# Two trunk layers on eight cores: bias factors built in the second pass, layer 1's first rows prepared beside the attention, finer pieces of work between the scores

## What was changed

Phase A: `ebias` is loaded through the context keys' staging buffer and its exponentials are taken in the second pass; they lie where the first pass's weights were, in two parts. The weights of the second pass are loaded one quarter after each of the first pass's groups 1 to 4. The convolution's steps lie a little denser. Phase B: the first keys, values and queries have buffers of their own, and their loads wait for TensorE's last step of the second pass; GpSimd no longer loads `ebias` ahead of the output weights. The output projection is cut into eight steps a tile, a modulation step into four; four modulation steps now lie in the context attention, and `W1L` and the rest come earlier. The first four rows of layer 1 (YL) are loaded after query tile 19, normalised before the last two output projections, and transposed and modulated between them. Buffers are laid out anew for this.

```diff
@@ order_a2
-            if (i > 1 or (i == 1 and w >= 9)) and g < NGRP and w % 3 != 2:
+            if (i > 1 or (i == 1 and w >= 9)) and g < NGRP and w % 4 != 3:
                 out.append(("CV", g))
...
-                    if ln[0][0] == "LW" and n == 3:
+                    if ln[0][0] == "LW" and n == 2:
                         break
...
+            if i >= 4 and g == NGRP and w > first_qm and (w - first_qm) % 3 == 1 and et < 8:
+                out.append(("ET", et))
+                et += 1
@@ out_steps
-        steps += [[("OP", n, 0)] + ([("FQ", n - 1), ("XR", n + 1)] if n > 0 else []), [("OP", n, 1), ("FIN", n)]]
+        steps += [[("OP", n, nn, part)] for nn in range(2) for part in range(4)]
+        if n > 0:
+            steps[-8] += [("FQ", n - 1), ("XR", n + 1)]
+        steps[-1].append(("FIN", n))
@@ order_b
-    ets = [[("ET", h)] for h in range(8)] + [[("XR", 0), ("XR", 1)]]
-    mods = sum([[[("MB", m)], []] for m in range(len(MODS1))], [])
+    mods = [[("MB", m, part)] for m in range(len(MODS1)) for part in range(4)]
...
-    out = spread(att_steps(0, 8), [[]] * 4 + ets + out_steps(0, 3))
-    out += spread(att_steps(8, 12), after_tiles(out_steps(3, 10), mods[:14], 1))
-    out += spread(att_steps(12, 16), after_tiles(out_steps(10, 14), mods[14:], 2))
+    out = spread(att_steps(0, 8), [[("XR", 0), ("XR", 1)]] + [[]] * 9 + out_steps(0, 3) + mods[:16])
+    out += spread(att_steps(8, 12), after_tiles(out_steps(3, 8), mods[16:], 4))
+    out += spread(att_steps(12, 16), after_tiles(out_steps(8, 13), w1, 1))
     out += [("RS",)]
-    out += spread(att_steps(16, 20), after_tiles(out_steps(14, 18), w1, 1))
+    out += spread(att_steps(16, 20), out_steps(13, 18)) + [("YL",)]
     out += spread(att_steps(20, 24), after_tiles(out_steps(18, 22), cw, 2))
     out += spread(att_steps(24, 25), out_steps(22, 23))
-    out += [("T2", 24)]
-    last = out_steps(23, 25)
-    out += last[0] + last[1] + [("CL",)]
-    for st in last[2:-1]:
-        out += st
-    out += [("CX", 0, jj) for jj in range(4)]
-    return out + last[-1] + [("FQ", 24)]
+    end = out_steps(23, 25)
+    a, b, c, d = (sum(end[i:i + 4], []) for i in range(0, 16, 4))
+    ct = [("CT", 0, p) for p in range(4)]
+    out += [("CX", 0, jj) for jj in range(4)] + a + b + [("T2", 24)] + ct[0:2] + c + ct[2:] + d + [("CL",)]
+    return out
@@ buffers
-    EB = [XY[:, i * 1664:(i + 1) * 1664] for i in range(2)]
+    EB = KV32[:].rearrange("p a b -> p (a b)")[:, 0:1664]
+    ETE = WAR[:, 0:8192].rearrange("p (h a b) -> p h a b", h=8, a=8)
+    ETI = WAR[:, 8192:13312].rearrange("p (h a b) -> p h a b", h=8, a=5)
+    KW = sb(eb, "KW", [8, 4, 128], BF16)
+    VW = sb(eb, "VW", [8, 8, 65], BF16)
+    QT = sb(eb, "QT", [4, 4, 128], BF16)
@@ SyncE
+            elif lab[0] == "ET":
+                h = lab[1]
+                if h == 0:
+                    for st in store_kv:
+                        sp.wait_ge(*st.total())
+                else:
+                    sp.wait_ge(*et_done.of(h - 1))
+                sp.dma_start(out=EB, in_=ebias[:, h * 1664:(h + 1) * 1664]).then_inc(*eb_in.landed(h))
-        sp.wait_ge(*cv_done.of(NGRP - 1))
+        sp.wait_ge(*mm_a.of(*last_a2(A2[-1])))
...
-            elif lab[0] == "CL":
-                sp.wait_ge(*av_mm.of(NT - 1, 3))
+            elif lab[0] == "YL":
+                sp.wait_ge(*pt_mul.of(9, 3))
                 for jj in range(4):
                     y0_load(sp, 0, jj)
+        sp.wait_ge(*av_mm.of(NT - 1, 3))
         for jj in range(4):
             y0_load(sp, 1, jj)
@@ GpSimd
-        pool.wait_ge(*mod0_mm.of("mod0"))
-        for g in range(4):
-            pool.dma_start(out=W0B[:, :, g * 512:(g + 1) * 512], in_=w0v[...]).then_inc(*w0b_in.landed(g))
+            if lab[0] == "U" and lab[2] == 0 and 1 <= lab[1] <= 4:
+                s = lab[1]
+                g = (3, 2, 0, 1)[s - 1]
...
+                pool.wait_ge(*u_done.of(gt_a(s, 0)))
+                pool.dma_start(out=W0B[:, :, g * 512:(g + 1) * 512], in_=w0v[...]).then_inc(*w0b_in.landed(g))
...
-        for h in range(2):
-            pool.dma_start(out=EB[h][:], in_=ebias[:, h * 1664:(h + 1) * 1664]).then_inc(*eb_in[h].landed(h))
         pool.dma_start(out=WO0[:], in_=w_out_0.rearrange("(k p) n -> p k n", p=128)).then_inc(*wo0_in.landed("WO0"))
...
+        for m in range(3):
+            mod1_load(m)
         for lab in ORDB:
@@ TensorE
-        pe.wait_ge(*phase_a_dve.of("end"))
+        for free in bank_a.left() + bank_v.left():
+            pe.wait_ge(*free)
...
-                for k in range(8):
+                for k in range(2 * part, 2 * part + 2):
                     mm = pe.matmul(ps[:, :], lhsT=z_tile(n, k), rhs=WO0[:, k, nn * 512:(nn + 1) * 512], ...)
+            elif kind == "CT":
+                transposed(0, lab[2])
@@ ScalarE
             elif kind == "ET":
                 h = lab[1]
                 if h == 0:
-                    act.wait_ge(*phase_a.of("end"))
-                act.wait_ge(*eb_in[h % 2].of(h))
-                act.activation(out=ET[:, h, :, :].rearrange("p a b -> p (a b)"), in_=EB[h % 2], func=AF.Exp).then_inc(*et_done.up(h))
+                    act.wait_ge(*cv_done.of(NGRP - 1))
+                act.wait_ge(*eb_in.of(h))
+                act.activation(out=ETI[:, h, :, :].rearrange("p a b -> p (a b)"), in_=EB[:, 0:640], func=AF.Exp)
+                act.activation(out=ETE[:, h, :, :].rearrange("p a b -> p (a b)"), in_=EB[:, 640:1664], func=AF.Exp).then_inc(*et_done.up(h))
```

More of the change, by code:

```diff
@@ L44, in total @@
     def total(self):
-        return self.handle, self.base + max(self.at.values())
+        return self.handle, self.base + max(self.at.values(), default=1)
 class Banks:
@@ L63, in frees, with left @@
         self.free[self.at.get(group, 0)] = (sig.handle, sig.base + sig.n + 1)
+    def left(self):
+        return [self.free[k] for k in range(self.n - len(self.tiles), self.n) if k in self.free]
     def vacant(self):
@@ L160, in order_a2 @@
         m += 1
+    while et < 8:
+        out.append(("ET", et))
+        et += 1
     out += ln
@@ L251, in after_tiles @@
     out = []
-    for i, st in enumerate(steps):
-        out += [st] + extra[i * each:(i + 1) * each]
+    for i in range(0, len(steps), 4):
+        out += steps[i:i + 4] + extra[i // 4 * each:(i // 4 + 1) * each]
     return out
@@ L440, in build_program @@
     SQ = [sb(ea, f"SQ{i}", [512], BF16) for i in range(2)]
-    KV32 = [sb(ea, f"KV32{i}", [512]) for i in range(4)]
+    KV32 = sb(ea, "KV32", [4, 512])
+    EB = KV32[:].rearrange("p a b -> p (a b)")[:, 0:1664]
     QKT = [sb(ea, f"QKT{i}", [4, 4, 128], BF16) for i in range(3)]
@@ L562, in build_program @@
     qg_in = [later(f"qg_in{i}", o) for i, o in enumerate(x_in)]
+    gb_in = [later(f"gb_in{i}", o) for i, o in enumerate(tp_in[0:4])]
     kv_in = [later(f"kv_in{i}", o) for i, o in enumerate(uw_in + store_h + store_u[0:2])]
@@ L681, in sp_program @@
             load_keys(j)
+        sp.wait_ge(*phase_a_dve.of("end"))
+        for n in range(4):
+            load_gates(n)
         for st in store_qk + store_v + store_gb:
@@ L815, in pool_program @@
                 continue
[L816 to L820, removed]
+            if lab[0] == "MB":
+                if lab[2] == 3 and lab[1] + 3 < len(MODS1):
                     pool.wait_ge(*m_mm.of("B", lab[1]))
                     mod1_load(lab[1] + 3)
[L823 to L826, removed]
             elif lab[0] == "FIN":
@@ L853, in pe_program, with transposed @@
     def pe_program(pe):
+        def transposed(s, pr):
+            nt = len(SUPC[s][1])
+            if pr == 0:
+                pe.wait_ge(*cxn_done.of(s, nt - 1))
+            if s == 0:
+                pe.wait_ge(*ex_done.of(NT - 1, 3, 2))
+            elif (s, pr) == (1, 0):
+                pe.wait_ge(*ob_done.of(NT - 1, 1))
+            elif s > 1 or pr > 1:
+                pe.wait_ge(*(ch_act if pr % 2 == 0 else ch_dve).of(*((s, pr - 2) if pr > 1 else (s - 1, pr + 2))))
+            for i in range(2):
+                for jj in range(nt):
+                    k = 2 * pr + i
+                    mm = pe.transpose(out=ct_tile(s, pr)[:, i * 512 + jj * 128:i * 512 + (jj + 1) * 128],
+                                      in_=XNC[:, jj, k * 128:(k + 1) * 128], identity=IDB[:])
+            mm.then_inc(*ct_mm.up(s, pr))
         pe.wait_ge(*sc_done.of("SCH"))
@@ L991, in pe_program @@
             elif kind == "MB":
-                m = lab[1]
+                _, m, part = lab
                 what, j = MODS1[m]
[L994 to L1001, removed]
-                    for k in range(8):
[L1003 to L1009, removed]
+                wa, q = WAR1[m % 3], part // 2
+                if part == 0:
+                    if m == 0:
+                        pe.wait_ge(*sc_done.of("SCB1"))
+                    pe.wait_ge(*war_in[m % 3].of(m))
+                    if free := bank_o.vacant():
+                        pe.wait_ge(*free)
```

(100 more changed lines are left out.)

142 lines of the change are left out of this document (61 added, 81 removed).

## The program it belongs to

```python
def even_layer(x, cond):            # layer 0, for context tokens and for sample tokens
    shift, scale, gate = split(silu(cond) @ w_ada_0 + b_ada_0, 3)
    h = rms_norm(x, norm_g_0) * (1 + scale) + shift
    a, b, ga, q, k, v, gb = split(h @ w_in_0)                  # 1024 -> 3584
    q, k = rms_norm(q, q_norm), rms_norm(k, k_norm)            # per head, 8 heads of 64
    y_conv = silu(layer_norm(conv31(a * sigmoid(b)) + conv_b, ln_g, ln_b))
    if context: y_att = softmax(q @ k.T * 0.125) @ v           # 256 keys, no bias
    else:                                                      # 8x16 window on a 64-wide grid
        s_win = where(col_ok, q @ k_win.T * 0.125 + rpb[relative row, relative column], -inf)
        s_ctx = q @ cache_k.T * 0.125                          # 512 cached keys, no bias
        y_att = softmax(concat(s_win, s_ctx)) @ concat(v_win, cache_v)
    z = concat(y_conv * silu(ga), y_att * silu(gb))
    return x + gate * (z @ w_out_0)

def odd_layer(y, cond):             # layer 1
    shift, scale, gate = split(silu(cond) @ w_ada_1 + b_ada_1, 3)
    u, g = split((rms_norm(y, norm_g_1) * (1 + scale) + shift) @ w_in_1)
    d = [window_mean(u_group, w) - u_group for w in (2, 4, 8, 16)]
    return y + gate * ((concat(d @ pool_w) * pool_scale * silu(g)) @ w_out_1)
# outputs: y of context and of sample after both layers, and layer 0's k and v of the context
```

## Where the time went without the edit

| what | us |
|---|---|
| time, median of 3 runs | 1175.65 (1175.5 to 1233.19) |
| the profiled execution, its own time | 1186.37 |
| its span on the slowest core, core 2 | 1184.1 |
| spans of all cores | 1161.7 to 1184.1 |
| mean granted TensorE clock by core | 0.930 to 0.941 |
| busy: TensorE / weight load / VectorE / ScalarE / GpSimd | 967.1 / 516.1 / 519.6 / 556.0 / 103.6 |
| chain that ended last, by engine | TensorE 60%, DMA 17%, ScalarE 8%, VectorE 7%, issue 6% |

### Its profile

How to read it: one execution, slowest core, us unless ns; L and a number is a source line. 1 busy time by engine, 2 the same in 40 slices (tenths; PEclk the granted TensorE clock), 3 DMA queues, 4 the chain that set the end, 5 groups by cost and what they waited for, 6 DMA issues and landing times.

```text
span 1184.1 us, 22364 instructions; the slowest of 8 cores (1161.7 to 1184.1 us)
## 1 busy us (share of the span) xinstructions
PE 967.1 (82%) x8048; PEld 516.1 (44%) x8048; DVE 519.6 (44%) x910; ACT 556.0 (47%) x863; POOL 103.6 (9%) x163
## 2 busy tenths in 40 slices
PE   0289999899999678760489899889729999999997
PEld 0234444455555244330245555545414445454453
DVE  2034344233547864430156555546601254353547
ACT  2145665553544357470556767768434314223120
POOL 4100000001011010020111100100100000000001
PEclk9999999999999889875589999989959999999999
DMA  9999941899894383139979965983492030312203
GB/s 202 177 175 222 217 150 56 199 278 268 227 243 130 54 196 82 37 108 193 217 212 196 203 138 129 203 184 101 122 223 98 1 135 26 125 73 72 89 19 125
DMA packets 97832, 174.78 MB, mean 148 GB/s; under 512 B 19448, under 2 KB 65672, under 8 KB 96320
## 3 DMA queue, kind: packets, MB, share of 16 engines
q0 software_dynamic: 56384, 81.92, 33.2%
q1 hardware_dynamic: 41344, 91.45, 27.5%
HBM read 152.04 MB, written 52.46 MB: 173 GB/s over the span
## 4 chain that ended last, share of the span: by engine, by line
PE 60%; DMA 17%; ACT 8%; DVE 7%; issue 6%; another core or an unknown queue 1%; POOL 1%; SPq 0%; ACTq 0%; DVEq 0%; POOLq 0%
PE psd L961 10%; PE psd L970 9%; PE psd L1118 7%; PE psd L1148 7%; PE psb L1070 7%; PE psd L1107 5%; PE psd L1024 4%; DMA XY<-ebias 4%; DMA W0B<-w_ada 4%; PE psd L1043 3%; DMA sU<-REG 3%; ACT PT L1302 2%; DMA WAR<-sY 2%; PE psb L907 2%; DVE BNS L1489 2%
## 5 line engine op out<-in xcount | busy, mean ns | idle before, releaser
L1302 ACT ACTIVATE PT<-psd 128x768 bf16<-128x768 f32 (+1 forms) x236 | 168.9, 775 | 73.5 <-PE psd L1024 72.4
L961 PE MATMUL psd<-HT,W0B 128*128 128x512 bf16 (+2 forms) x672 | 151.9, 375 | 13.5 <-DVE QKT L1459 10.0
L1024 PE MATMUL psd<-WAR 64*128 64x128 bf16 x792 | 55.6, 233 | 67.8 <-ACT PT L1302 55.8
L970 PE MATMUL psd<-WAR,HT 128*128 128x512 bf16 x400 | 89.5, 385 | 12.5 <-DMA WAR<-w_in 12.0
L961 PEld LDWEIGHTS psd<-HT,W0B 128*128 128x128 bf16 x672 | 62.3, 101 | 83.9 <-issue 28.1
L1107 PE MATMUL psd<-REG,ZGA 128*128 128x512 bf16 x400 | 91.1, 390 | 2.8 <-DVE ZGA L1601 2.8
L1118 PE MATMUL psd<-ZGA,REG 128*128 128x512 bf16 x384 | 89.4, 378 | 0.0
L1551 DVE TENSOR_TENSOR PT<-PT,ET 128x1280 bf16<-128x1280 bf16 (+1 forms) x68 | 55.0, 808 | 54.4 <-ACT PT L1302 54.2
L1459 DVE SCALAR_TENSOR_TENSOR QKT<-psd,PRM,TMP 128x512 bf16<-128x512 f32 (+2 forms) x56 | 39.9, 712 | 87.2 <-ACT TMP L1254 87.1
L1243 ACT ACTIVATE SQ<-psd 128x512 bf16<-128x512 f32 (+2 forms) x56 | 31.5, 563 | 80.3 <-PE psd L961 77.2
L1024 PEld LDWEIGHTS psd<-WAR 64*128 64x128 bf16 x792 | 26.1, 97 | 96.1 <-issue 91.9
(11 more groups left out here) (154 smaller groups left out, 1551.2 us busy)
## 6 DMA issues: line engine op xcount, KB each, us to landing
WAR<-sW SPq DMA_DIRECT2D x34, 480.0 KB, 8.7
sY<-XY POOLq DMA_DIRECT2D x25, 512.0 KB, 5.5
REG<-xs SPq DMA_DIRECT2D x19, 512.0 KB, 8.3
XY<-xs SPq DMA_DIRECT2D x17, 512.0 KB, 6.3
YR<-sY SPq DMA_DIRECT2D x16, 512.0 KB, 6.6
XY<-ebias POOLq DMA_DIRECT2D x8, 832.0 KB, 7.7
REG<-w_ada POOLq DMA_DIRECT2D x12, 512.0 KB, 9.5
ys<-YR POOLq DMA_DIRECT2D x12, 512.0 KB, 2.9
```

The source lines that it names most:

```text
L961: mm = pe.matmul(ps[:, :N], lhsT=w[:, k, col:col + 128], rhs=hT[:, k, :N], start=(k == 0), stop=(k == 7))
L970: mm = pe.matmul(ps[:, :], lhsT=hT[:, k, jj * 128:(jj + 1) * 128], rhs=w[:, k, col:col + 512], start=(k == 0), stop=(k == 7))
L1024: mm = pe.matmul(ps[:, hh, i * 128:(i + 1) * 128], lhsT=CK[pr, c, key * 128:(key + 1) * 128] if ctx else KW[pr, key % 8, c, :], rhs=QT[pr, ...
L1302: act.activation(out=pt[:, :, 3 * gi:3 * gi + k, :].rearrange("p h a b -> p h (a b)"), in_=bank_s.tile(*lab)[:, :, :k * 128], func=AF.Exp) ...
```

## Expected

TensorE was taken to bound the kernel wherever it has work, the change acting mostly where it has none. Gains of 28 (head), 25 (turn), 5 (start) and 2 (pieces) sum to 60: 1175.65 - 60 = 1116 us, range 1094 to 1142.

## Timing with the edit

The edit cost 0.89% of the run time.

The changed kernel takes 1191.44 us, median of 13 runs, against 1177.48 us for the kernel before in 13 runs beside it. The ratio of the two is 1.0089, 95% interval 1.0058 to 1.012: it is slower by 0.9%, where 1116 us was forecast. Some runs of either kernel fell in a slower state, in which the cores of one die show a lower clock; the medians have them in, the ratio leaves them out. The profiled execution took 1185.11 us, its span on the slowest core 1183.2 us.

A forecast was written before the change was run, and what follows sets the result against it.

The forecast's parts named there:

- the head of the attention: At the attention's start: moving three `ebias` transfers, 43.4 us together, into the second pass gives back 28 us after charges of 5 and 10.
- the turn to layer 1: Between attention and layer 1: rows loaded earlier end TensorE's 23.4 us wait for the first normalised row; 25 us gained in all.
- the finer pieces: Between the attention's scores: projection and modulation cut into finer pieces, counted as a gain of 2 us.
- the bias factors: In the second pass: eight exponentials of 1.60 us, 12.8 us of added ScalarE work, charged as a loss of only 5 us.
- that charge: At the attention's head: the early output projection waits for output weights, cached keys and values and modulation loads, charged 10 us.
- The start: Before the second pass: loading its weights later shortens TensorE's 12.0 us wait for the first pass's weights, giving back 5 us.
- strongest way to the other side: Second pass stalls 20 us, head held up 43 us, only layer 1's gain left: near 1170 us; within 2% had chance 0.07.

## Review

### Why the prediction was wrong

The prediction saw two holes, at the head of the attention (from the first exponential of scores to the end of the eighth query tile) and at the turn to layer 1, and expected 60 us back. The kernel got 0.9% slower: one hole was closed, the other was filled with new waits, and other parts of the change cost more than the closed one gave.

Main cause. The change carries costs as large as its gain of 25 us at the turn: the finer pieces of projection and modulation cost some 21 us, the bias factors and the convolution's spacing 11 and 8 us in the second pass, and the head gave back 1.0 us where 33 us were forecast. With three parts of it undone (the splitting of projection and modulation, the convolution's denser spacing, the early place of the first projections), and the rest kept, the kernel took 1138.65 us, the kernel before 1168.41 beside it, a ratio of 0.9747 where the whole change has 1.0089. Undone singly they gave 0.0176, 0.0067 and 0.0117 of the time, undone together 0.0342. On TensorE's side (medians of the cores with complete records) the whole change brought the idle time from 210 to 206 us only and the busy time from 960 to 971 us, for the same matmuls; with the three parts undone they are 171 and 958 us.

- The turn to layer 1: 25 us were forecast, from TensorE's wait of 23.4 us for the first normalised row. This was right: the stretch from the last query tile to layer 1's first projection went from 36.2 to 11.2 us, and the wait is gone.
- The finer pieces, "I count as 2", a gain for which no reason was given: the worst step, wrong in sign. With projection and modulation unsplit, the ratio was 0.9913 instead of 1.0089, some 21 us. Pieces spread evenly over all steps leave almost no distance between the last matmul into a PSUM bank and the next piece that needs a bank, nor between a finished row and the square that ScalarE takes of it. In the last nine query tiles TensorE then waited 6.6 us for VectorE to empty a bank and ScalarE 8.6 us for a row, with the exponentials behind it; unsplit, these waits were 0 and 0.4 us and the stretch fell from 121.8 to 109.6 us. TensorE's idle time makes some 9 of these 12.2 us, its busy time 3 (105.1 to 102.0 us). That the idle time comes of the two waits is read from them going together; neither was taken away alone. The Trainium skill's page "PSUM — Partial Sum Buffer", section "Engine vs sequencer instructions", calls the queues of ScalarE and VectorE strict FIFO; the traces agree, the exponentials came after the square that waited.
- The head of the attention: 43.4 us of `ebias` transfers were taken off and 10 us charged for the output weights, cached keys and values and modulation loads that stay there. It took 84.6 us before and 83.6 after; the step that failed is that charge. On a core near the median the chain ran instead through the output weights (22.21 us), a store of finished rows queued behind modulation loads (19.82 us) and a modulation load (12.84 us), 54.9 us together. A wait's length had been taken for its worth, though the DMA engines were busy 0.89 of that stage, with other loads too. Moving the first projections to the head's last third, with the same transfers, gave 14 us of it; halving the output weights and leaving out nine modulation loads, with the same order, gave 14 us as well.
- The bias factors in the second pass, "I charge 5": of 12.8 us of exponentials 5 were charged, with no reason given for the rest, beside a row in which ScalarE is busy 15.35 of 20 us. Without the factors the pass is 11 us shorter (10 by the ratio, 1.0004), so nearly all of the 12.3 us measured on ScalarE came out at the end. ScalarE is idle for half of the pass, but its idle time lies between links of a chain with TensorE and VectorE, where 1.76 us of foreign work delays the next link. The DMA share of 0.17 given for the pass is that of its last 20 us; over the whole pass it was 0.63. ScalarE still never waited for an `ebias` load there.
- The convolution's spacing is not in the prediction at all, a line of the diff that looked like bookkeeping. It cost 8 us of the second pass (311.4 us with the old spacing, about 319 with the denser one). About half of it is in matmuls that took longer, at a granted clock of 0.93 where it is 0.95 with the old spacing (medians of the cores). Why the denser order costs this much stays open.
- The start, 5 us from loading the second pass's weights later, because they share the DMA engines with the first pass's: the wait they were to shorten was 12.0 us before and 12.6 us after on the slowest cores, and all that comes before the second pass was 1.5 us shorter. The load that ends the wait stands in its queue behind four loads of layer 0's modulation weights from 7.6 us on, and landed at 63.9 us before and 64.5 us after.

The prediction's own strongest way to the other side had much of this: the second pass stalled by 20 us (23.6 measured), the output projection and modulation loads holding up the head as long as `ebias` did, and layer 1's gain alone left, near 1170 us. It lacked the cost of the pieces, and all outcomes within 2% of the kernel before had been given a chance of 0.07.

### What to carry to other kernels

Waits of 43 us for transfers are worth what is left once the next transfer in the queue binds: list the loads that start at the same point and the first instruction that needs each, and put work that needs none of them in front. Cutting work into finer pieces is no free gain in in-order queues. What the waits here suggest, though no run kept the pieces and changed only this: keep some steps between the last piece into a buffer and the next piece that needs a buffer, and between a result and the queue that reads it. And a bundle of changes is judged by its parts: here the kernel with three of them taken back is 2.5% faster than the kernel before, while the whole is 0.9% slower.

### What the runs showed of the hardware

A 512 KB store of finished rows lands in 4.4 us as a median (kernel after, core 3), and in 19.8 us at the head, where it landed 1.6 us after three 512 KB loads issued before it on the same queue. Loads on the other queue were slow there as well: with the projections moved later, TensorE waited 16.1 us for two 128 KB loads of queries from SyncE's queue, which landed after 11.0 and 17.0 us; the median of such loads is 7.4 us (core 3 of that kernel). They too had other loads before them on their own queue. The Trainium skill's page "DMA: Bandwidth & Descriptors", section "Queues, rings and completion order", says that each DMA engine takes turns between the queues it has work for, a packet at a time; the slow query loads agree with that, but no run here shows the rule itself.

Waits cost twice here: the granted clock of the head was 0.59 before and 0.65 after, of full speed. On core 1 of the kernel after, TensorE waited 20.5 us for the output weights, at a granted clock of 0.50. In the next 6.5 us the clock was 0.53 and a pair of projection matmuls took 1.01 to 1.04 us, the level of 1.2 GHz; in the 6.5 us after those it was 1.00 and a pair took 0.59 to 0.60 us, at 2.4 GHz.
